# Turning a feed-forward layer's inner rows on VectorE with SBUF transfers instead of on TensorE

## The chip, the cores and the metric

The kernel runs on one core of one Trainium2 chip. The metric is the device time of one execution in microseconds. A core has TensorE (PE in the profile, with its weight loads as PEld), VectorE (DVE), ScalarE (ACT), GpSimd (POOL) and SyncE (SP), each with an instruction queue of its own, and 16 DMA engines that all queues share. The engines meet through semaphores only.

## The reference, cut to what matters

Two transformer blocks run one after the other on 256 tokens of width 1024, in float32. Each holds two feed-forward layers (FFNs) with an inner width of 2816, four in all, around a token mixer. Only the FFNs matter here:

```python
def swiglu(h, w_gu, w_down):
    g, u = jnp.split(h @ w_gu, 2, axis=-1)
    return (jax.nn.silu(g) * u) @ w_down

x = x + 0.5 * swiglu(rmsnorm(x, ffn1_norm[i]), ffn1_wgu[i], ffn1_wdown[i])
```

The second block also computes nine modulation rows from a vector `c` and a matrix `w_ada` of 1024 by 9216. The kernel computes them beside the first three FFNs.

## The kernel before, in words

**Weights.** All weights pass through a ring of eight units of 128x1024 float32 (`raw`). SP loads a unit as soon as PE has used the one that held its slot (`load_unit`, L513). ACT rounds it to a high part `w_hi` (L636) and DVE writes what is left, `w_lo` (L1151), over the raw data. A product is then three matmuls: high by high, low by high, high by low. `Stream.to(n)` in the ACT and DVE programs says how far the splits have to be before the next step of that engine; each runs in its own written order, and a wait holds up everything behind it.

**An FFN** (`ffn_part`, one on ACT at L771, one on DVE at L1358, one on PE at L2111) has an up part of 44 units from `up` and a down part of 22 units from `dn`. The up part is cut into 11 blocks (`UPB`) of 256 inner columns, four units each. Block `j` gives, for each of the two token tiles `t`, 256 gate and 256 up columns in one PSUM bank `acc(t, j % 2)`. ACT takes silu of the gate half into `sg`, DVE multiplies it with the up half into `hid` (L1383, L1386), tokens on partitions. PE may start block `j` only when the product of block `j - 2` is done, as it overwrites its banks.

**The turn.** The down part needs the inner columns on partitions. `turn_hidden` (L2176) turns one block with four PE transposes (L2182) into PSUM bank 4 or 5, one or two units behind the end of the block. ACT copies the bank rounded into `hid_hi` (`hidden_hi`, L800), DVE writes the rest into `hid_lo` (`hidden_lo`, L1404). Both hold all 22 chunks of 128 inner columns. Row unit `k` of the down part multiplies chunk `k` (`row_unit`, L1982; the first two in `first_down`, L2160, split by column halves so that the last block's product has time; the last four in `last_rows` or `last_halves`).

**Beside it**, in the first three FFNs, POOL loads pieces of `w_ada` into a ring of three (`ada`), and DVE adds them up (`ada_products`, L1422); `fold_mods` (L1435) and `sum_mods` (L2185) finish the rows.

Of the kernel before, what the change touches and what calls it, by code (L numbers as in the profile page):

```python
# [25 lines left out]
P = 128  # L26
# [102 lines left out]
def two_blocks(nc, A, consts, out):  # L129
    ctx = ExitStack()  # L130
    with ctx:
# [84 lines left out]
        hid_lo, _, e = place("hid_lo", [P, FC, S], F32R, e)  # L216
# [3 lines left out]
        hid, _, END = place("hid", [P, 2, T, HALF], F32, e)  # L220
# [68 lines left out]
        def acc(t, s):  # L289
            return ps[:, 2 * t + s, :]  # L290

# [125 lines left out]
        FFN = ["f0", "f1", "f2", "f3"]  # L417

# [93 lines left out]
        def _(sp):  # L512
# [11 lines left out]

            xs = A["x"][0].rearrange("(t p) d -> p t d", p=P)
# [4 lines left out]
            for u in range(XQ, NU):  # L530
                load_unit(u)
# [99 lines left out]
        def _(act):  # L631
# [139 lines left out]
            def ffn_part(f):  # L771
                up, dn = ffn[f]
                for j in range(UPB):
# [3 lines left out]
                    if j == 1 and f == 0:  # L777
                        act.wait_ge(sem("par_ready"), 1)
# [11 lines left out]
                w.to(dn + 5)  # L790
                hidden_hi(f, UPB - 1)
# [8 lines left out]
            def hidden_hi(f, j):  # L800
                act.wait_ge(sem("hid_turned"), f * UPB + j + 1)
                act.activation(hid_hi[:, 2 * j:2 * j + 2, :].rearrange("p c n -> p (c n)"), ps[:, 4 + j % 2, :], ACT.Copy)\
                   .then_inc(sem("hid_hi_ready"), 1)
# [109 lines left out]
            act.wait_ge(sem("gain0_ready"), 1)  # L913
# [232 lines left out]
        def _(dve):  # L1146
# [211 lines left out]
            def ffn_part(f):  # L1358
                up, dn = ffn[f]
                for j in range(UPB):  # L1360
                    w.to(up + 4 * j + 6)
                    if f == 0 and j == 1:

                        dve.wait_ge(sem("par_turned"), 1)
                        dve.tensor_copy(par[:, :, :].rearrange("p c r -> p (c r)"), ps[:, 7, 0:KC * NROW]).then_inc(sem("par_ready"), 1)
# [5 lines left out]
                    if j >= 1:  # L1371
                        hidden_lo(f, j - 1)
                    take_mods(FFN[f], j - 1)
                    if f < 3:
                        ada_products(ADA_F * f + ADA_AT[j], ADA_AT[j + 1] - ADA_AT[j])
                    if j < UPB - 1:
                        w.to(up + 4 * j + 8)
                    for t in range(T):
                        dve.wait_ge(sem("silu_ready"), 2 * (f * UPB + j) + t + 1)
                        if j >= 2:  # L1380
                            dve.wait_ge(sem("hid_turned"), f * UPB + j - 1)
                        if f < 2:
                            i = dve.scalar_tensor_tensor(hid[:, j % 2, t, :], acc(t, j % 2)[:, HALF:], rstd[:, t:t + 1],  # L1383
                                                         sg[:, j % 2, t, :], ALU.mult, ALU.mult)
                        else:
                            i = dve.tensor_tensor(hid[:, j % 2, t, :], sg[:, j % 2, t, :], acc(t, j % 2)[:, HALF:], ALU.mult)  # L1386
# [4 lines left out]
                hidden_lo(f, UPB - 1)  # L1391
                for n in range(4):
                    if f < 3:
                        ada_products(ADA_F * f + ADA_AT[UPB] + 2 * n, 2)
                    w.to(dn + 8 + 3 * n)
                    if n == 1:
                        take_mods(FFN[f], UPB)
                if f < 3:
                    gate_lo(f)
                w.to(dn + 20)  # L1400
# [3 lines left out]
            def hidden_lo(f, j):  # L1404
                dve.wait_ge(sem("hid_hi_ready"), f * UPB + j + 1)
                dst, hf = (b[:, 2 * j:2 * j + 2, :].rearrange("p c n -> p (c n)") for b in (hid_lo, hid_hi))
                dve.tensor_tensor(dst, ps[:, 4 + j % 2, :], hf.bitcast(F32), ALU.subtract).then_inc(sem("hid_lo_ready"), 1)
# [192 lines left out]
            dve.wait_ge(sem("gain0_turned"), 1)  # L1600
            dve.tensor_copy(gain0[:, :], ps[:, 1, 0:KC]).then_inc(sem("gain0_ready"), 1)
            dve.wait_ge(sem("gain0_ready"), 1)
# [327 lines left out]
        def _(pe):  # L1930
# [180 lines left out]
            def ffn_part(f, late=None):  # L2111
                up, dn = ffn[f]
                for j in range(UPB):
# [5 lines left out]
                    for i in range(4):  # L2119
# [3 lines left out]
                        if f == 0 and j == 0 and i == 3:  # L2123
# [4 lines left out]
                            ins.then_inc(sem("par_turned"), 1)  # L2128
                        if j >= 1 and i == (2 if j == 1 else 1):
                            turn_hidden(f, j - 1)  # L2130
                        if i == 3:
                            sum_mods(FFN[f], j)
                for k in range(FC - SKEW):
                    if k == 2:
                        turn_hidden(f, UPB - 1)
                    if f == 1 and k == 8:

                        pe.wait_ge(sem("pin_landed"), 16)
                        pe.wait_ge(sem("hid_lo_ready"), f * UPB + UPB)
# [4 lines left out]
                    pe.wait_ge(sem("hid_lo_ready"), f * UPB + k // 2 + 1)  # L2144
# [5 lines left out]
                    if k == 4:  # L2150
# [3 lines left out]
                pe.wait_ge(sem("hid_lo_ready"), f * UPB + UPB)  # L2154
# [5 lines left out]
            def first_down(f, u):  # L2160

                for n in (1, 0):
                    if n == 0:
                        pe.wait_ge(sem("hid_ready"), f * UPB + UPB)
# [10 lines left out]

            def turn_hidden(f, j):  # L2176
                pe.wait_ge(sem("hid_ready"), f * UPB + j + 1)
                if j >= 2:
# [447 lines left out]
```

## Time and profile before

| | us |
|---|---|
| median of three runs | 1354.86 |
| lowest and highest run | 1354.81, 1355.17 |
| the profiled execution, known by its span from first to last instruction | 1354.2 |
| PE busy in it | 1339.0 |
| DVE busy | 930.6 |
| ACT busy | 749.4 |

The profile is one execution. Busy time is the time in which an engine had an instruction running; matmuls overlap, so the sum of their durations is above the busy time. The page cuts the span into 40 slices of 34 us. The first FFN's blocks run from 12 to 136 us and its down part to 199, the second FFN from 425 to 624, the third from 650 to 844 and the fourth from 1168 to 1348.

### The profile page before, as it was taken

To read this page: it belongs to the slowest core of one execution; us is meant where nothing else is said; L and a number is where in the kernel's file an instruction comes from. 1 tells how busy PE (TensorE), PEld (TensorE's weight loads), DVE (VectorE), ACT (ScalarE), POOL (GpSimd) and SP (SyncE) were. 2 spreads that over 40 slices of the span, in tenths; PEclk is the share of its full clock that TensorE was granted. 3 is DMA by queue.
4 is the path that set the end of the run, shared out by engine and by line. 5 is a ranking of instruction groups with operands and counts; after the bars stand their busy time and mean duration, and the time that the engine had idled before them with its cause. 6 is when DMAs were issued, how large, how long until landed. Compare 5 with 4: busy or idle time off the path is not lost.

```text
span 1354.2 us, 17190 instructions
## 1 busy us (share of the span) xinstructions
PE 1339.0 (99%) x6599; PEld 1117.7 (83%) x6599; DVE 930.6 (69%) x1334; ACT 749.4 (55%) x1169; POOL 67.2 (5%) x132
## 2 busy tenths in 40 slices
PE   9999999999999999999999999999999999999998
PEld 6888888888888888888788888889988888788886
DVE  6677867856656777877767787678866455755553
ACT  6444448567864544446845444766457664744442
POOL 3100100000000000010000010100000000000000
PEclk9999999999999999999999999999999999999999
DMA  9888866543376678885577885665544355556662
GB/s 282 290 262 277 310 199 190 167 117 108 100 243 195 214 252 272 289 288 167 168 245 250 279 290 150 202 173 159 168 140 112 108 172 169 166 180 184 187 190 88
DMA packets 167057, 270.89 MB, mean 200 GB/s; under 512 B 14242, under 2 KB 114826, under 8 KB 166976
## 3 DMA queue, kind: packets, MB, share of 16 engines
q1 hardware_dynamic: 154240, 226.66, 53.8%
q0 software_dynamic: 12576, 43.06, 9.5%
q8 instruction: 53, 0.87, 0.3%
q14 instruction: 28, 0.23, 0.0%
q10 hardware_dynamic: 160, 0.07, 0.0%
HBM read 268.66 MB, written 1.05 MB: 199 GB/s over the span
## 4 chain that ended last, share of the span: by engine, by line
PE 94%; DVE 3%; ACT 1%; DMA 1%; issue 0%; POOL 0%; DVEq 0%; SPq 0%; ACTq 0%
PE ps L1982 25%; PE ps L1947 16%; PE ps L1949 16%; PE ps L1948 16%; PE ps L2171 2%; PE ps L1961 1%; PE ps L2182 1%; PE ps L1962 1%; PE ps L1963 1%; PE ps L2065 1%; PE ps L2067 1%; PE ps L2066 1%; PE ps L2488 1%; PE ps L1997 1%; PE ps L2086 1%; PE ps L2255 1%
## 5 line engine op out<-in xcount | busy, mean ns | idle before, releaser
L1151 DVE TENSOR_TENSOR w_lo<-raw,w_hi 128x1024 fp32r<-128x1024 f32 (+2 forms) x431 | 515.1, 1214 | 249.1 <-ACT w_hi L636 246.9
L636 ACT ACTIVATE w_hi<-raw 128x1024 fp32r<-128x1024 f32 (+2 forms) x431 | 448.5, 1054 | 330.5 <-DMA raw<-in_ffn_wgu_dram 92.8
L1947 PE MATMUL ps<-w_hi,a_hi 128*128 128x512 f32 (+1 forms) x976 | 390.5, 400 | 1.1 <-DVE w_lo L1151 0.8
L1949 PE MATMUL ps<-w_hi,a_lo 128*128 128x512 f32 (+1 forms) x976 | 379.5, 389 | 0.0
L1948 PE MATMUL ps<-w_lo,a_hi 128*128 128x512 f32 (+1 forms) x976 | 378.5, 388 | 0.0
L1949 PEld LDWEIGHTS ps<-w_hi,a_lo 128*128 128x128 f32 x976 | 183.3, 188 | 38.8
L1947 PEld LDWEIGHTS ps<-w_hi,a_hi 128*128 128x128 f32 x976 | 183.6, 188 | 36.1 <-DVE w_lo L1151 1.0
L1948 PEld LDWEIGHTS ps<-w_lo,a_hi 128*128 128x128 f32 x976 | 183.8, 188 | 34.6
L1982 PE MATMUL ps<-w_hi,hid_hi 128*128 128x512 f32 x300 | 93.5, 393 | 0.0
L1982 PE MATMUL ps<-w_lo,hid_hi 128*128 128x512 f32 x300 | 92.5, 390 | 0.0
L1982 PE MATMUL ps<-w_hi,hid_lo 128*128 128x512 f32 x300 | 92.5, 390 | 0.0
L1422 DVE SCALAR_TENSOR_TENSOR acc_m<-ada,csil,acc_m 128x1024 f32<-128x1024 f32 x63 | 80.7, 1281 | 5.9 <-DMA ada<-in_w_ada_dram 2.4
L1982 PEld LDWEIGHTS ps<-w_hi,hid_lo 128*128 128x128 f32 x300 | 56.3, 188 | 11.9
L1982 PEld LDWEIGHTS ps<-w_lo,hid_hi 128*128 128x128 f32 x300 | 56.3, 188 | 11.8
L1982 PEld LDWEIGHTS ps<-w_hi,hid_hi 128*128 128x128 f32 x300 | 55.4, 188 | 10.8
L549 POOL DMA_DIRECT2D ada<-in_w_ada_dram x72 | 38.1, 530 | 440.1 <-DVE acc_m L1422 273.4
L1961 PE MATMUL ps<-a_hi,w_hi 128*128 128x256 f32 x160 | 45.9, 287 | 0.0
L1982 PE MATMUL ps<-w_hi,a_hi 128*128 128x512 f32 x144 | 45.4, 396 | 0.5 <-DVE a_lo L1355 0.5
L1963 PE MATMUL ps<-a_lo,w_hi 128*128 128x256 f32 x160 | 45.3, 283 | 0.0
L1962 PE MATMUL ps<-a_hi,w_lo 128*128 128x256 f32 x160 | 45.3, 283 | 0.0
L1982 PE MATMUL ps<-w_lo,a_hi 128*128 128x512 f32 x144 | 44.4, 390 | 0.0
L1982 PE MATMUL ps<-w_hi,a_lo 128*128 128x512 f32 x144 | 44.4, 390 | 0.0
(433 smaller groups left out, 1640.4 us busy)
## 6 DMA issues: line engine op xcount, KB each, us to landing
raw<-in_ffn_wgu_dram SPq DMA_DIRECT2D x176, 256.0 KB, 4.2
raw<-in_w_in_dram SPq DMA_DIRECT2D x88, 512.0 KB, 3.7
raw<-in_w_gu_dram SPq DMA_DIRECT2D x176, 256.0 KB, 3.3
ada<-in_w_ada_dram POOLq DMA_DIRECT2D x72, 512.0 KB, 5.4
raw<-in_ffn_wdown_dram SPq DMA_DIRECT2D x44, 512.0 KB, 4.6
raw<-in_w_dn_dram SPq DMA_DIRECT2D x44, 512.0 KB, 4.3
raw<-in_w_in_dram SPq DMA_DIRECT2D x36, 256.0 KB, 3.1
raw<-in_w_out_dram SPq DMA_DIRECT2D x16, 512.0 KB, 4.1
```

Source lines behind the costliest of these rows:

```text
L549: pool.dma_start(ada[:, i % 3, :], w_ada[k, :, m * D:(m + 1) * D]).then_inc(sem(f"ada_landed{i % 3}"), 16)
L636: act.activation(w_hi[:, u % RING, 0:nk * n], raw[:, u % RING, 0:nk * n], ACT.Copy).then_inc(hi_ready, 1)
L1151: dve.tensor_tensor(w_lo[:, u % RING, 0:nk * n], raw[:, u % RING, 0:nk * n], w_hi[:, u % RING, 0:nk * n].bitcast(F32), ALU.subtract).then_ ...
L1422: ins = dve.scalar_tensor_tensor(acc_m[:, m % 2, :], ada[:, i % 3, :], csil[:, k:k + 1], acc_m[:, m % 2, :], ALU.mult, ALU.add)
L1947: pe.matmul(dst(t)[:, 0:n], a[0], slot(u, w_hi, kk, n), start=kc == 0, stop=False)
L1948: pe.matmul(dst(t)[:, 0:n], a[0], slot(u, w_lo, kk, n), start=False, stop=False)
L1949: i = pe.matmul(dst(t)[:, 0:n], a[1], slot(u, w_hi, kk, n), start=False, stop=kc == KC - 1)
L1961: pe.matmul(dst, hi, a_hi[:, kc, :], start=kc == 0 and q % 2 == 0, stop=False, skip_group_check=True)
L1962: pe.matmul(dst, lo, a_hi[:, kc, :], start=False, stop=False, skip_group_check=True)
L1963: i = pe.matmul(dst, hi, a_lo[:, kc, :], start=False, stop=kc == KC - 1, skip_group_check=True)
L1982: i = pe.matmul(ps[:, bank + 2 * t + n, :], a[x_], slot(u, w_, 0, D, 512 * n, 512 * (n + 1)), start=kc == 0 and x_ == 0 and w_ is w_hi, st ...
L2171: i = pe.matmul(ps[:, 2 * t + n, :], a[x_], slot(u + k, w_, 0, D, 512 * n, 512 * (n + 1)), start=k == 0 and x_ == 0 and w_ is w_hi, stop=F ...
```

## The change

PE's transposes of the inner rows are gone, with `turn_hidden` and its four calls. A turn of 128x128 is made in two steps instead. DVE transposes the 32x32 pieces of a whole block in one instruction (`turn_blocks`, right behind the product that writes `hid`), into `turned_even` or `turned_odd`, two blocks to a buffer. Then 16 transfers from SBUF to SBUF (`gather_hidden`) bring the pieces to their partitions. They are issued by SP between its weight loads: two per unit for the first four groups of two blocks, four per unit for the last two groups. They land in rows of `hid_lo` that are not written yet (`gathered`); for the last two groups these are the rows of the first eight chunks, which PE has used by then, since the unit load just ahead of the transfers waits for it.

`hidden_hi` and `hidden_lo` work on a group of two blocks instead of one, from SBUF instead of PSUM, and rearrange the pieces as they write. They stand at blocks 5, 7 and 9 and at three places of the down part. `hid` has one buffer instead of two. In the last block the `ada_products` move from ahead of the product to behind the transpose, and one `sum_mods` from row unit 4 to 6. Three pairs of semaphores share one name (`params_...`) without a change in order.

```diff
@@ memory
         hid_hi, _, e = place("hid_hi", [P, FC, S], F32R, ARENA)
-        hid_lo, _, e = place("hid_lo", [P, FC, S], F32R, e)
+        hid_raw, HR0, _ = place("hid_raw", [P, FC * S], F32, e)
+        hid_lo, _, e = place("hid_lo", [P, FC, S], F32R, HR0)
...
-        hid, _, END = place("hid", [P, 2, T, HALF], F32, e)
+        hid, _, e = place("hid", [P, 2, T, P], F32, e)
+        turned_even, _, END = place("turned_even", [P, 4, 2, P], F32, e)
+        turned_odd, _, _ = place("turned_odd", [P, 4, 2, P], F32, KD0)
...
+        def gathered(m):
+            at = 4 * S * (m + 1 if m < HGROUPS - 2 else m - HGROUPS + 2)
+            return hid_raw[:, at:at + min(4, FC - 4 * m) * S]
+        def by_piece(v, m):
+            return v[:, 4 * m:min(4 * m + 4, FC), :].rearrange("p c (t n) -> p (c t) n", t=T).rearrange("p b (i u) -> p b i u", u=32)
@@ SP
+            def gather_hidden(f, m, part, parts):
+                n = min(2, UPB - 2 * m)
+                if part == 0:
+                    sp.wait_ge(sem("blocks_turned"), f * UPB + min(2 * m + 2, UPB))
+                dst = gathered(m).rearrange("p (i b n) -> p i b n", i=4, b=n)
+                for k in range(16 // parts * part, 16 // parts * (part + 1)):
+                    i, q = k // 4, k % 4
+                    sp.dma_start(dst[32 * q:32 * q + 32, i], turned(m)[32 * i:32 * i + 32, q, 0:n]).then_inc(sem(f"gathered{m % 2}"), 16)
+            gather_at = {}
+            for f in range(4):
+                at = ffn[f][0] + RING + 11
+                for m in range(HGROUPS):
+                    parts = 8
+                    if m >= HGROUPS - 2:
+                        parts = 4
+                        at = ffn[f][1] + RING + 4 * (m - HGROUPS + 3)
+                    for part in range(parts):
+                        gather_at[at] = (f, m, part, parts)
+                        at += 1
...
             for u in range(XQ, NU):
+                if u in gather_at:
+                    gather_hidden(*gather_at[u])
                 load_unit(u)
@@ ACT
-                    if j >= 1:
-                        hidden_hi(f, j - 1)
+                    if j >= 5 and j % 2 == 1:
+                        hidden_hi(f, (j - 5) // 2)
...
-                w.to(dn + 5)
-                hidden_hi(f, UPB - 1)
+                w.to(dn + 6)
+                hidden_hi(f, HGROUPS - 3)
+                w.to(dn + 14)
+                hidden_hi(f, HGROUPS - 2)
...
+                w.to(dn + 18)
+                hidden_hi(f, HGROUPS - 1)
...
+            def hidden_hi(f, m):
+                act.wait_ge(sem(f"gathered{m % 2}"), 256 * (HGROUPS // 2 * f + m // 2 + 1))
+                act.activation(by_piece(hid_hi, m), gathered(m).rearrange("p (i b u) -> p b i u", i=4, u=32), ACT.Copy).then_inc(sem("hid_hi_ready"), 1)
@@ DVE
-                    if f < 3:
+                    if f < 3 and j < UPB - 1:
                         ada_products(ADA_F * f + ADA_AT[j], ADA_AT[j + 1] - ADA_AT[j])
...
                     i.then_inc(sem("hid_ready"), 1)
+                    turn_blocks(f, j)
+                    if f < 3 and j == UPB - 1:
+                        ada_products(ADA_F * f + ADA_AT[j], ADA_AT[j + 1] - ADA_AT[j])
...
+            def turn_blocks(f, j):
+                dve.wait_ge(sem("hid_ready"), f * UPB + j + 1)
+                before = HGROUPS // 2 * f + j // 4
+                if j % 2 == 0 and before > 0:
+                    dve.wait_ge(sem(f"gathered{j // 2 % 2}"), 256 * before)
+                dve.transpose(turned(j // 2)[:, :, j % 2, :].rearrange("p q (b u) -> p q b u", u=32),
+                              hid[:, :, :, :].rearrange("p c t (q u) -> p q (c t) u", u=32)).then_inc(sem("blocks_turned"), 1)
@@ PE
-                        if j >= 1 and i == (2 if j == 1 else 1):
-                            turn_hidden(f, j - 1)
...
-                    if k == 2:
-                        turn_hidden(f, UPB - 1)
...
-                    pe.wait_ge(sem("hid_lo_ready"), f * UPB + k // 2 + 1)
+                    pe.wait_ge(sem("hid_lo_ready"), HGROUPS * f + k // 4 + 1)
...
-                    if k == 4:
+                    if k == 6:
                         sum_mods(FFN[f], UPB)
...
-            def turn_hidden(f, j):
-                pe.wait_ge(sem("hid_ready"), f * UPB + j + 1)
-                if j >= 2:
-                    pe.wait_ge(sem("hid_lo_ready"), f * UPB + j - 1)
-                for c in range(2):
-                    for t in range(T):
-                        i = pe.transpose(ps[:, 4 + j % 2, c * S + t * P:c * S + (t + 1) * P], hid[:, j % 2, t, c * P:(c + 1) * P], ident)
-                i.then_inc(sem("hid_turned"), 1)
```

## Rows read from the trace of the kernel before

**Rows 1.** The page's busy times (us, share, instructions) and the clock by slices.

```profile
PE 1339.0 (99%) x6599; PEld 1117.7 (83%) x6599; DVE 930.6 (69%) x1334; ACT 749.4 (55%) x1169; POOL 67.2 (5%) x132
PEclk9999999999999999999999999999999999999999
```

**Rows 2.** The chain that ended last, by engine.

```profile
PE 94%; DVE 3%; ACT 1%; DMA 1%; issue 0%; POOL 0%; DVEq 0%; SPq 0%; ACTq 0%
```

**Rows 3.** Groups by line, PE: count | busy us, mean ns | idle before.

```profile
L2182 PE MATMUL ps<-const,hid 128*128 128x128 f32 x176 | 26.4, 272 | 0.0
```

**Rows 4.** Timeline of PE, fourth FFN: start us, us, line, operation, count.

```profile
1190.80 0.60 PE L2182 MATMUL ps<-const,hid 128*128 128x128 f32 x4
1191.16 0.48 PE L1947 MATMUL ps<-w_hi,a_hi 128*128 128x512 f32 x1
...
1239.69 0.39 PE L1948 MATMUL ps<-w_lo,a_hi 128*128 128x512 f32 x1
...
1247.40 0.39 PE L1949 MATMUL ps<-w_hi,a_lo 128*128 128x512 f32 x1
...
1282.06 0.48 PE L1947 MATMUL ps<-w_hi,a_hi 128*128 128x512 f32 x1
```

**Rows 5.** Groups by line and form, DVE and ACT: count | busy, mean ns | idle.

```profile
L1435 DVE STREAM_TRANSPOSE ps<-acc_m 128x1024 f32<-128x1024 f32 x6 | 7.5, 1250 | 0.0
L1407 DVE TENSOR_TENSOR hid_lo<-ps,hid_hi 128x512 fp32r<-128x512 f32 x44 | 30.2, 686 | 10.9 <-ACT hid_hi L802 10.9
L802 ACT ACTIVATE hid_hi<-ps 128x512 fp32r<-128x512 f32 x44 | 25.9, 589 | 30.1 <-PE ps L2182 30.1
L636 ACT ACTIVATE w_hi<-raw 128x1024 fp32r<-128x1024 f32 x426 | 445.7, 1060 | 330.5 <-DMA raw<-in_ffn_wgu_dram 92.8 <-DMA raw<-in_w_gu_dram 74.7 <-DMA raw<-in_w_dn_dram 47.0
```

**Rows 6.** Stretches: PE, PEld, DVE, ACT, POOL busy us, PEclk, DMA share, GB/s.

```profile
150.00:170.00 20.00, 20.00 (x91) 16.60 (x90) 15.16 (x18) 7.43 (x7) 1.59 (x3) 1.00 0.92 330
...
500.00:520.00 20.00, 20.00 (x92) 16.55 (x91) 13.02 (x15) 9.22 (x13) 2.11 (x4) 1.00 0.84 261
520.00:540.00 20.00, 20.00 (x94) 16.48 (x93) 18.75 (x23) 10.31 (x14) 2.12 (x4) 1.00 0.81 266
...
1200.00:1220.00 20.00, 20.00 (x94) 16.55 (x93) 10.83 (x12) 9.40 (x13) 0.00 (x0) 1.00 0.59 184
```

**Rows 7.** DMA issues: engine, operation, count, KB each, median us to landing.

```profile
raw<-in_ffn_wgu_dram SPq DMA_DIRECT2D x176, 256.0 KB, 4.2
...
qb<-Frow POOLq DMA_DIRECT2D x1, 16.0 KB, 2.3
```

**Rows 8.** Timeline of SP, first FFN: one unit's two loads, the next's first.

```profile
59.49 0.37 SPq L522 DMA_DIRECT2D raw<-in_ffn_wgu_dram  x1
59.90 0.47 SPq L523 DMA_DIRECT2D raw<-in_ffn_wgu_dram  x1
62.21 0.37 SPq L522 DMA_DIRECT2D raw<-in_ffn_wgu_dram  x1
```

**Rows 9.** Timeline of PE, first FFN: hand-over to the down part.

```profile
136.35 0.39 PE L2171 MATMUL ps<-w_hi,hid_hi 128*128 128x512 f32 x1
...
139.07 0.39 PE L2171 MATMUL ps<-w_hi,hid_hi 128*128 128x512 f32 x1
...
142.15 0.71 PE L1982 MATMUL ps<-w_hi,hid_hi 128*128 128x512 f32 x2
```

**Rows 10.** Timeline of DVE, the same hand-over and down part.

```profile
133.78 2.67 DVE L1422 SCALAR_TENSOR_TENSOR acc_m<-ada,csil,acc_m 128x1024 f32<-128x1024 f32 x2
...
137.06 0.88 DVE L1383 SCALAR_TENSOR_TENSOR hid<-ps,rstd,sg 128x256 f32<-128x256 f32 x2 [0.61 <-ACT sg L788]
...
140.28 3.49 DVE L1151 TENSOR_TENSOR w_lo<-raw,w_hi 128x1024 fp32r<-128x1024 f32 x3
...
173.20 2.36 DVE L1151 TENSOR_TENSOR w_lo<-raw,w_hi 128x1024 fp32r<-128x1024 f32 x2 [0.94 <-ACT w_hi L636]
176.61 1.22 DVE L1151 TENSOR_TENSOR w_lo<-raw,w_hi 128x1024 fp32r<-128x1024 f32 x1
```

More of the change, by code:

```diff
@@ L290, in acc, with turned @@
             return ps[:, 2 * t + s, :]
+        def turned(m):
+            return turned_odd if m % 2 else turned_even
+        def gathered(m):
[3 more added lines that the diff above has]
+            return v[:, 4 * m:min(4 * m + 4, FC), :].rearrange("p c (t n) -> p (c t) n", t=T).rearrange("p b (i u) -> p b i u", u=32)
         def wide(t):
@@ L1370, in ffn_part @@
                         dve.tensor_copy(maskD[:, :], const[:, C_D:C_D + P]).then_inc(sem("mask_ready"), 1)
-                    if j >= 1:
-                        hidden_lo(f, j - 1)
+                    if j >= 5 and j % 2 == 1:
+                        hidden_lo(f, (j - 5) // 2)
                     take_mods(FFN[f], j - 1)
-                    if f < 3:
+                    if f < 3 and j < UPB - 1:
                         ada_products(ADA_F * f + ADA_AT[j], ADA_AT[j + 1] - ADA_AT[j])
@@ L1379, in ffn_part @@
                         dve.wait_ge(sem("silu_ready"), 2 * (f * UPB + j) + t + 1)
[L1380 to L1381 removed]
+                        if f + j > 0:
+                            dve.wait_ge(sem("blocks_turned"), f * UPB + j)
+                        dst, gate, up_rows = hid[:, :, t, :], *(b.rearrange("p (c n) -> p c n", n=P) for b in (sg[:, j % 2, t, :], acc(t, j % 2)[:, HALF:]))
                         if f < 2:
[L1383 to L1384 removed]
+                            i = dve.scalar_tensor_tensor(dst, up_rows, rstd[:, t:t + 1], gate, ALU.mult, ALU.mult)
                         else:
[L1386 removed]
+                            i = dve.tensor_tensor(dst, gate, up_rows, ALU.mult)
                     i.then_inc(sem("hid_ready"), 1)
+                    turn_blocks(f, j)
+                    if f < 3 and j == UPB - 1:
+                        ada_products(ADA_F * f + ADA_AT[j], ADA_AT[j + 1] - ADA_AT[j])
                     if f < 3 and j in (6, 10):
@@ L1394, in ffn_part @@
                         ada_products(ADA_F * f + ADA_AT[UPB] + 2 * n, 2)
+                    if n == 0:
+                        w.to(dn + 6)
+                        hidden_lo(f, HGROUPS - 3)
                     w.to(dn + 8 + 3 * n)
+                    if n == 2:
+                        hidden_lo(f, HGROUPS - 2)
                     if n == 1:
@@ L1399, in ffn_part @@
                     gate_lo(f)
+                w.to(dn + 18)
+                hidden_lo(f, HGROUPS - 1)
                 w.to(dn + 20)
@@ L1402, in ffn_part, with hidden_lo @@
                 w.to(dn + FC + (1 if f == 2 else 2))
[L1404 to L1407, printed above, removed]
+            def turn_blocks(f, j):
[5 more added lines that the diff above has]
+                              hid[:, :, :, :].rearrange("p c t (q u) -> p q (c t) u", u=32)).then_inc(sem("blocks_turned"), 1)
+            def hidden_lo(f, m):
+                dve.wait_ge(sem("hid_hi_ready"), HGROUPS * f + m + 1)
+                if m >= 1:
+                    dve.wait_ge(sem("hid_lo_ready"), HGROUPS * f + m)
+                dve.tensor_tensor(by_piece(hid_lo, m), gathered(m).rearrange("p (i b u) -> p b i u", i=4, u=32), by_piece(hid_hi, m).bitcast(F32), ALU.subtract)\
+                   .then_inc(sem("hid_lo_ready"), 1)
             def ada_products(i0, n):
@@ L2352, in _ @@
             pe.wait_ge(sem("gain0_landed"), 16)
-            pe.transpose(ps[:, 1, 0:KC], grow8[:, :], ident[0:KC, 0:KC]).then_inc(sem("gain0_turned"), 1)
+            pe.transpose(ps[:, 1, 0:KC], grow8[:, :], ident[0:KC, 0:KC]).then_inc(sem("params_turned"), 1)
             turn("f0", x, (0,))
```

29 lines of the change are left out of this document (11 added, 18 removed).

## The prediction

> **What bounds the kernel now.** I read the page's busy times first. PE is busy for 1339.0 of 1354.2 us, DVE for 69% and the granted clock is full in every slice [rows 1], so 15 us of PE idle is all that any other engine costs today. The chain that ended last says the same by another road: 94% of the span is PE work, 3% DVE, 1% a DMA [rows 2]. The reader should take from these two that an instruction taken off PE is worth its place on PE, as long as nothing behind it becomes late; and that busy time on DVE, ACT or the DMA engines costs nothing until it makes PE wait. The profiled span is 1354.2 us and the median of the three runs 1354.86, so 0.7 us lie around the span; I work in the span and add them back.
>
> **The part that is taken off PE.** The transposes of the inner rows stand on one line, 176 of them, 44 groups of four (11 blocks in each of four FFNs), mean 272 ns, 26.4 us busy [rows 3]. Neither 26.4 nor 176 x 272 ns is their price, since matmuls overlap. The price is read from starts. In the second block's last FFN, where nothing but the block's own work runs, the first matmul behind one group of transposes starts at 1191.16 and the one behind the group eight blocks later at 1282.06 [rows 4]: 90.90 us, 11.363 a block. A block is 48 matmuls of 512 columns, and 34 undisturbed ones take from 1239.69 to 1247.40 [rows 4], 0.2267 us each, so 48 take 10.88. One group of four transposes costs 0.48 us of PE, with the slow first matmul behind it included. 44 x 0.484 = 21.3 us. PE never idles ahead of them (idle 0.0 [rows 3]), so no stall is hidden in this number. Their weight loads go with them.
>
> **What is added on DVE.** Each block gets one blockwise transpose of 128x512. The nearest row is the same operation on 128x1024 into PSUM, 1250 ns [rows 5]: half of it is 0.63 us, my value; the upper bound is the whole 1.25, if its finer four-dimensional pattern doubled it. It cannot be a gain. 44 x 0.63 = 28 us of DVE. The product that writes `hid` keeps its size. The low part stays one subtraction over the same elements: 44 of 686 ns [rows 5] become 20 of about 1.22 us (a weight unit's low part has the same 128x1024 [rows 10]) and 4 of 0.69, 27 us against 30. The ACT copies likewise: 44 of 589 ns become 20 of about 1.06 (the weights' row) and 4 of 0.59 [rows 5]. ACT is busy for 10.31 us of 20 in the densest stretch [rows 6], and the new waits on it stand behind weight splits whose loads are issued after the gathers.
>
> Does DVE become late? The densest stretch, 520 to 540 us, has 18.75 us of DVE in 20 [rows 6]. Two blocks' transposes add 1.2 (at most 2.3) and PE's faster pace asks for the same in 19.2 us: overfull by 0.8 to 1.9 us for this one stretch; the stretch ahead of it has 13.02 in 20 [rows 6]. The cover is the ring of eight weight units. It is used up only where a unit's low part is written after PE wants it; I check that at its worst place below. The transpose stands behind the product on which PE's next-but-one block waits, not ahead of it. Behind it are queued the low parts of weights for units six to eight ahead.
>
> **What is added on SP and the DMA engines.** A group of two blocks is moved by 16 transfers of 32 rows of 1 KB: 96 transfers an FFN, 384 in all, on SP's queue between weight loads, two to a load in the up part and four in the down part. SP spends 0.37 and 0.47 us on a unit's two loads and comes back 2.72 us later for the next [rows 8]; two more make about 1.7 us, and in the down part one load and four gathers about 2.3. It fits, because they are issued in the time in which SP waits for the next ring slot. The one new wait on SP is for the second block's transpose. It stands three units (8.2 us) behind the end of that block on PE; the product ends 1.6 us after a block where nothing delays it [rows 9, 10], the transpose 0.63 later, and a pair of `w_ada` products ahead of it would add 2.67 [rows 10]: 2 to 5 us. Behind this wait hang all weight loads.
>
> On the DMA engines: in the last FFN, with no loads of `w_ada` about, 184 GB/s of 1 KB rows take a share of 0.59 [rows 6]. 0.59 x 16 engines x 1024 B / 184 GB/s = 52.5 ns a row of 1 KB. Two gathers are 64 rows, 64 x 52.5 / 16 = 0.21 us of all engines per unit of 2.72, a share of 0.08. No row of before shows a gather of this shape; the nearest moves 16 KB from SBUF to SBUF and lands in 2.3 us, sooner than the 256 KB loads' 4.2 [rows 7], so I take the same price per row as from HBM and double it for the upper bound. With 0.8 to 0.9 busy in the FFNs that also load `w_ada`, the engines come close to full but not over, but for one stretch: 150 to 170 us stands at 0.92 [rows 6], and there the last two groups go, 1024 rows of at most 1 KB in about 22 us: 3.4 us of engine time (6.7 at the double price) against 0.08 x 22 = 1.8 free. Loads get later by 1.6 us (4.9) there.
>
> **The tightest place** is the down part of the first FFN. PE starts it at 136.35 and its second half pass at 139.07 [rows 9]. That pass needs the last block's product, which ends at 137.06 + 0.88 = 137.94 [rows 10]. The change keeps it there, since it moves two products of `w_ada` (2.67 us, at 133.78 [rows 10]) from ahead of it to behind the transpose. They then stand ahead of the low part of unit 4: 141.5 today (the first of three at 140.28 [rows 10]) becomes 141.5 + 2.67 + 0.63 = 144.8; PE asks for it at 142.15 + 2 x 2.72 = 147.6 [rows 9]. It holds by 2.8 us. At the far end the last group must be ready when PE reaches row unit 18, at 142.15 + 16 x 2.72 = 185.7, less the 0.5 that PE gains here. The low part of unit 19 ends today at 176.61 + 1.22 = 177.8 [rows 10]. Added ahead of it: 0.63 transpose, 2 x 1.22 low parts less the 0.69 that goes, 1.6 from the DMA, and the last low part itself, 0.69: 177.8 + 4.7 = 182.5, 2.7 us early. With both upper bounds (0.62 and 3.3 more) it is 186.4, a stall of 1.2 us. Unit 17 is safe: ready at 174.4 [rows 10], wanted at 182.9. So nothing gets late at my values; no stall eats the 21.3.
>
> **The sum.** Span 1354.2 - 21.3 = 1332.9, with the 0.7 around it 1333.6 us.
>
> **The rivals.**
>
> *A, full gain*, 1333.6: PE's low idle, the cover of 8.5 us at unit 17 and the free time on SP speak for it.
>
> *B, part of it given back*: the mechanism works, but in the three FFNs with `w_ada` the last gathers or a DVE that is over nine tenths busy make PE wait in the down part. The bounds above give 1.2 us an FFN; with the hand-over of unit 4 late as well, by the 2 us that a late `w_ada` load could add, some 3 us: 3 x 1.2 to 3 x 3 = 4 to 9 us, 1337 to 1343. For it speak 0.92 of the DMA engines and 18.75 of 20 us of DVE [rows 6]; against it that both last one stretch only.
>
> *C, the weight stream becomes the bound* in the three FFNs with `w_ada`, which then keep their old pace: only the fourth gains, 11 x 0.484 = 5.3 us, 1349.5. Against it: ACT and DVE run eight units ahead, and 0.8 to 0.9 of the DMA engines leaves the 0.08.
>
> *D, slower*: the gathers hold SP's queue one after another, so that weights stand behind them. Taken to the end with the landing of 2.3 us [rows 7], two gathers and a unit's loads (0.59 x 2.72 = 1.6) need 6.2 us where PE wants a unit every 2.72. 3.5 us late per unit over 32 units, less the cover of 8.5 us, is 103 us an FFN and 411 in all: 1745. It decides from the point where it eats 21.3 us, 5.3 an FFN: (8.5 + 5.3) / 32 = 0.43 us late per unit, that is (2.72 + 0.43 - 1.6) / 2 = 0.77 us of the queue for each gather, against 0.11 by rows. Against it: a unit's two loads land 4.2 us after issue [rows 7], yet two are issued every 2.72 us [rows 8], so what lies between issue and landing does not hold the queue. The Trainium skill speaks for D: its page "DMA: Bandwidth & Descriptors" gives a fixed cost of about 2.0 us for a DMA (section Anatomy of one DMA) and advises to coalesce, as transfers under 64 KB are mostly overhead (section Rules for kernel authors); these are of 32 KB. Were that cost paid in series, its 2.08 us a gather would give an estimate of about 1690. The trace agrees with it as a delay (2.3 us to landing [rows 7]) and speaks against it as an occupation.
>
> *E*, that the change doesn't do what it says, would need the transposes still on PE; their function is deleted, so it has no chance of its own.
>
> **How the numbers follow.** A 0.79, B 0.13, C 0.03, D 0.05. The likeliest is A, 1333.6. The lower end is 1331.5: nothing but the 44 groups leaves PE, and a few tenths of idle around them may go too. The upper end takes in B, 1343. C and D, 0.08 in all, stay outside. Faster by over 0.2% (2.7 us, about what a measurement of this kernel can tell from no change) are A, B and C, 0.95; of D, 0.01 lies about its point of decision, within 0.2%, and 0.04 beyond it, slower.
>
> **What would show it.** The transposes' line is gone from PE and a block takes 10.88 us between like matmuls, not 11.36. DVE shows 44 stream transposes of 0.6 to 0.7 us. 384 transfers with `turned_even` or `turned_odd` as source land in 2 to 5 us, and the DMA share of the last FFN rises from 0.6 to 0.7. PE's idle time stays near 15 us; if it grows in the down parts of the first three FFNs, ended by the low part of `hid` or of the weights, it is B; if waits on weight loads run through whole FFNs, it is C or D, told apart by the FFN without `w_ada`. A block of over 11 us with PE never idle would make the price of 0.484 wrong.

## The result: 1345.9 us, faster by 9.0 us where 21.3 were forecast

The changed kernel takes 1345.86 us (1345.79 to 1346.17), the kernel before 1354.84 beside it; the ratio is 0.9933 [0.9919, 0.9947]. The forecast, 1333.6 with a range up to 1343.0, asked for 0.9843. The gain has the right sign and less than half its size.

The profile page of the changed kernel: busy times, clock by slices, the chain's first line, in the order of [rows 1, 2].

```profile
PE 1322.7 (98%) x6423; PEld 1103.4 (82%) x6423; DVE 955.6 (71%) x1358; ACT 746.8 (56%) x1149; POOL 67.2 (5%) x132
PEclk9999989999999999999999999999999999999999
PE 93%; DVE 3%; ACT 2%; issue 1%; DMA 1%; SPq 0%; DVEq 0%; POOL 0%; ACTq 0%
```

PE is busy for 16.3 us less, but the span of 1344.0 us holds 21.3 us of PE idle where 15.2 stood before, and one slice lost the full clock. So 5.0 us of the price did not come off PE's busy time, and 6.1 us of it became waiting.

Did the transposes cost what was said? The timeline of PE in the last FFN, two like matmuls eight blocks apart:

```profile
1180.03 0.39 PE L2010 MATMUL ps<-w_hi,a_hi 128*128 128x512 f32 x1
...
1267.07 0.39 PE L2010 MATMUL ps<-w_hi,a_hi 128*128 128x512 f32 x1
```

87.04 us, 10.88 a block, against 11.363 in [rows 4]. The saving is there to the last hundredth. It is there in the other FFNs too: from the first matmul of this line (L1947 before) to the first one of the down part, all four are shorter by 4.8 to 4.9 us, with ten turns in between. So it is lost elsewhere. The waits of PE put one line at the top (us in total, times, longest):

```profile
PE ps L2245 <- issue: 6.8, 3, 3.4
```

L2245 is the gate: behind row unit 14 of the first three down parts, PE sums the modulation row that gates the FFN (`sum_mods`), as a product with `m_hi` and `m_lo`. `m_lo` is written by DVE (`gate_lo`, L1441 before, L1504 after). In DVE's list it stands behind the low parts of the weights up to unit 18 of the down part (in both kernels), four units beyond the place where PE asks for it. So weights that land late hold it up although it does not need them. The timeline of PE in the first and the third FFN:

```profile
171.75 0.61 PE L2045 MATMUL ps<-w_hi,hid_lo 128*128 128x512 f32 x2
175.74 0.77 PE L2245 MATMUL ps<-m_hi,onesr 128*128 128x512 f32 x1 [3.37 <-issue]
...
177.58 1.05 PE L2045 MATMUL ps<-w_hi,hid_hi 128*128 128x512 f32 x2
...
818.64 0.47 PE L2245 MATMUL ps<-m_hi,onesr 128*128 128x512 f32 x1 [2.01 <-issue]
...
819.68 1.06 PE L2045 MATMUL ps<-w_hi,hid_hi 128*128 128x512 f32 x2
```

and of DVE in the first:

```profile
163.80 1.23 DVE L1194 TENSOR_TENSOR w_lo<-raw,w_hi 128x1024 fp32r<-128x1024 f32 x1 [0.68 <-ACT w_hi L676]
164.94 1.22 DVE L1469 TENSOR_TENSOR hid_lo<-hid_raw,hid_hi 128x1024 fp32r<-128x1024 f32 x1
...
174.42 1.22 DVE L1504 TENSOR_TENSOR m_lo<-acc_m,m_hi 128x1024 fp32r<-128x1024 f32 x1
```

PE starts 0.1 us after `m_lo` is written, here and in the other two FFNs (a wait of 1.42 us in the second). The profile names no releaser ("issue"); the times do. Behind the first and the third wait a pair of row matmuls takes 1.05 us, not 0.61: the clock fell. The same stretch by windows (PE, PEld, DVE, ACT, POOL busy, granted clock, DMA share, GB/s), with half a microsecond inside the first wait and one window of the last FFN:

```profile
150.00:160.00 10.00, 10.00 (x47) 8.31 (x46) 9.16 (x13) 2.12 (x2) 1.59 (x3) 1.00 1.04 346
160.00:170.00 10.00, 10.00 (x46) 8.29 (x45) 7.55 (x8) 4.13 (x4) 0.00 (x0) 1.00 0.87 283
170.00:180.00 10.00, 6.63 (x21) 5.05 (x20) 9.03 (x10) 7.37 (x8) 0.00 (x0) 0.72 0.55 202
180.00:190.00 10.00, 10.00 (x43) 8.20 (x43) 3.85 (x4) 2.12 (x2) 0.54 (x1) 0.94 0.56 177
...
174.50:175.00 0.50, 0.00 (x0) 0.00 (x0) 0.50 (x1) 0.50 (x2) 0.00 (x0) 0.50 0.94 324
...
1200.00:1220.00 20.00, 20.00 (x90) 16.57 (x89) 11.82 (x15) 10.43 (x13) 0.00 (x0) 1.00 0.69 213
```

0.28 and 0.06 of 10 us are 3.4 us lost to the clock at the first wait, the equivalent of 6.8 us at half of 2.4 GHz; behind the third it stood at half for 3.4 us, 1.7 lost. But the clock was at half from 174.5 on, 1.3 us before the first wait ended, and 0.6 of the 5.1 us cost nothing beside the wait. The waits' 6.8 and the clock's other 4.5 make 11.3 us, all of the missing 12.3 but 1.0.

The kernel before, at the same gate in the three FFNs, by its timelines of PE

```profile
177.90 0.40 PE L2197 MATMUL ps<-m_hi,onesr 128*128 128x512 f32 x1
...
603.00 0.47 PE L2197 MATMUL ps<-m_hi,onesr 128*128 128x512 f32 x1
...
825.01 0.40 PE L2197 MATMUL ps<-m_hi,onesr 128*128 128x512 f32 x1
```

and of DVE:

```profile
175.48 1.22 DVE L1441 TENSOR_TENSOR m_lo<-acc_m,m_hi 128x1024 fp32r<-128x1024 f32 x1
...
600.54 1.23 DVE L1151 TENSOR_TENSOR w_lo<-raw,w_hi 128x1024 fp32r<-128x1024 f32 x1 [3.88 <-ACT w_hi L636]
601.69 1.22 DVE L1441 TENSOR_TENSOR m_lo<-acc_m,m_hi 128x1024 fp32r<-128x1024 f32 x1
...
821.53 1.22 DVE L1441 TENSOR_TENSOR m_lo<-acc_m,m_hi 128x1024 fp32r<-128x1024 f32 x1
```

`m_lo` was ready at 176.7, 602.9 and 822.7, which is 1.2, 0.1 and 2.3 us ahead of the gate. PE takes 0.1 us behind a release, as above, so what it had to spare (its cover) was 1.1 us in the first FFN, nothing in the second and 2.2 in the third. The profile before showed this, and the prediction did not count it.

SyncE in the first down part of the changed kernel (start, us, line):

```profile
155.47 2.41 SPq L549 DMA_DIRECT2D hid_raw<-turned_odd  x4
157.92 0.58 SPq L535 DMA_DIRECT2D raw<-in_ffn_wdown_dram  x1
158.54 2.41 SPq L549 DMA_DIRECT2D hid_raw<-turned_odd  x4
160.99 0.58 SPq L535 DMA_DIRECT2D raw<-in_ffn_wdown_dram  x1
```

A load every 3.07 us, and PE uses a unit in 2.72. The other prices: DVE's groups (count, busy, mean ns, idle before), then the DMA issues (count, KB each, median us to landing).

```profile
L1462 DVE STREAM_TRANSPOSE turned_even<-hid 128x512 f32<-128x512 f32 x24 | 17.1, 712 | 0.8
L1469 DVE TENSOR_TENSOR hid_lo<-hid_raw,hid_hi 128x1024 fp32r<-128x1024 f32 x20 | 24.4, 1218 | 0.0
```

```profile
raw<-in_ffn_wdown_dram SPq DMA_DIRECT2D x44, 512.0 KB, 6.2
hid_raw<-turned_even SPq DMA_DIRECT2D x192, 32.0 KB, 4.5
hid_raw<-turned_odd SPq DMA_DIRECT2D x64, 16.0 KB, 3.9
```

### The profile page after: what moved, and what is told of

Read it like the earlier page. It is cut to its first block, busy times and chain, and to the rows that moved or that the text cites. A ratio compares the mean times of both kernels' runs of the same rounds, so it can differ in the third digit from the quotient of the medians.

```text
span 1344.0 us, 17245 instructions
## 1 busy us (share of the span) xinstructions
PE 1322.7 (98%) x6423; PEld 1103.4 (82%) x6423; DVE 955.6 (71%) x1358; ACT 746.8 (56%) x1149; POOL 67.2 (5%) x132
## 3 DMA queue, kind: packets, MB, share of 16 engines
HBM read 268.66 MB, written 1.05 MB: 201 GB/s over the span
## 4 chain that ended last, share of the span: by engine, by line
PE 93%; DVE 3%; ACT 2%; issue 1%; DMA 1%; SPq 0%; DVEq 0%; POOL 0%; ACTq 0%
PE ps L2045 25%; PE ps L2010 16%; PE ps L2012 16%; PE ps L2011 16%; PE ps L2228 2%; PE ps L2024 1%; PE ps L2025 1%; PE ps L2026 1%; PE ps L2128 1%; PE ps L2536 1%; PE ps L2130 1%; PE ps L2129 1%; PE ps L2060 1%; PE ps L2149 1%; PE ps L2303 1%
## 5 line engine op out<-in xcount | busy, mean ns | idle before, releaser
L2010 PE MATMUL ps<-w_hi,a_hi 128*128 128x512 f32 (+1 forms) x976 | 386.3, 396 | 0.7 <-DVE w_lo L1194 0.4
```

Source lines behind the costliest of these rows:

```text
L2010: pe.matmul(dst(t)[:, 0:n], a[0], slot(u, w_hi, kk, n), start=kc == 0, stop=False)
```

## The experiments

**Theory G**: what was lost is the wait at the gate and the clock behind it. Four kernels take it apart.

**The sum moved.**

```diff
-                    if k == 14:
+                    if k == 16:
                         sum_mods(FFN[f], UPB + 1)
```

> The changed kernel with one edit: PE sums the gate row behind row unit 16 of the down part instead of 14. Theory G (the gate): all that was lost is PE's wait for the low part of the gate row (m_lo) at this one place in the first three FFNs, 3.4, 1.4 and 2.0 us, and the stretches at half clock that follow two of them (6.8 and 3.4 us, 5.1 us lost). Two row units are 5.4 us later, so no wait is left: the clock stays whole, 1333.6 to 1335. Rival S (the stream): DVE and the DMA engines are late altogether, the gate only shows it first; PE then waits just behind, on row units 16 to 21 or in the last rows, and the time stays above 1340.

1333.99 us, ratio 0.9841 [0.9827, 0.9856]. In the timelines of DVE and of PE the low part starts at 174.03 and PE sums 2.1 us after its end, at 177.36; in the others 4.2 and 2.7 us after.

```profile
174.03 1.22 DVE L1504 TENSOR_TENSOR m_lo<-acc_m,m_hi 128x1024 fp32r<-128x1024 f32 x1
```

```profile
177.36 0.40 PE L2245 MATMUL ps<-m_hi,onesr 128*128 128x512 f32 x1
```

No wait, no fall of the clock in an FFN: 11.9 us came back, and this kernel is the fastest of the study. It still makes all the transfers and all the steps on DVE, so these cost next to nothing but at the gate.

**The same move in the kernel before**, as the control.

> The kernel before, with the gate's sum on TensorE two row units later (behind row unit 16 instead of 14), nothing else. Control for the first experiment: there the same move gave back 11.9 us to the changed kernel. Theory G (the gate's low part was the wait that took the gain, and in the kernel before it was covered by 1.2, 0.1 and 2.3 us): nothing waits there in the kernel before, so the move is worth nothing: 1354.8 us, between 1353.5 and 1356. Rival (the move helps for a reason of its own, for instance a better mix of the sum with the row blocks): 1343 to 1350, that is several us faster than the kernel before as well.

1355.06 us, ratio 1.0 [0.9991, 1.001]. The move has no worth of its own.

**The wait filled.** Six matmuls that nobody reads, ahead of PE's wait:

```diff
                     if m % 3 == 2:
+                        busy(6, 5)
                         pe.wait_ge(sem("gate_lo"), m // 3 + 1)
```

> The changed kernel with six idle-filling bf16 matmuls of 512 columns on PE (1.4 us, into a free PSUM bank) ahead of the wait for the gate row in the first three FFNs. Nothing gets ready sooner. If the half-clock stretches come from PE's idle time, then idle of 2.0, 0 and 0.6 us is left, the clock falls after none or one of them, and the time drops by the 5.1 us of lost clock: 1340 to 1342.5. If the clock has another cause, it stays at 1345.9.

1344.15 us (1342.05 to 1345.29), ratio 0.9916 [0.9900, 0.9933]: 1.7 us gained, outside both expectations. They take 1.5 us, and in the first FFN PE idles 2.2 us more behind them (timeline of PE):

```profile
172.07 1.47 PE L2155 MATMUL ps<-maskD,identb 128*128 128x512 bf16 x6
175.75 0.50 PE L2246 MATMUL ps<-m_hi,onesr 128*128 128x512 f32 x1 [2.21 <-DVE m_lo L1504]
```

There the clock fell as well, for 3.4 us; in the third FFN 0.3 us of idle was left and it didn't fall. One stretch of 3.4 us at half clock was left where 10.2 us had been, but the filling was too short to tell the two losses apart. It has one use: the releaser that "issue" hid is now named, `m_lo`.

**The gate late in the kernel before.** `gate_lo` makes the same low part three times.

```diff
+                for _ in range(2):
+                    then(dve.tensor_tensor(m_lo[:, :], acc_m[:, (3 * f + 2) % 2, :], m_hi[:, :].bitcast(F32), ALU.subtract))
                 dve.tensor_tensor(m_lo[:, :], ...).then_inc(sem("gate_lo"), 1)
```

> The kernel before with VectorE computing the gate's low part three times over instead of once (the same value, the last one releases TensorE), 2 x 1.22 us and two short waits more, some 2.6 us, in each of the first three FFNs. No transposes are taken out, no transfer is added. Theory G: TensorE, which had 1.2, 0.1 and 2.3 us to spare there, now waits about 1.4, 2.5 and 0.3 us in the three FFNs, 4.2 us; the clock drop that followed a wait of 2.0 us and more in the changed kernel adds 1.7 to 3.4 us behind the second: 1358.5 to 1363, middle 1360.5. Rival (the loss came with the transfers or with VectorE's transposes, and the gate's wait only showed it): 1354.9, since 7.8 us of VectorE's time, a hundredth of its idle time, would not be felt.

1357.93 us (1355.85 to 1361.39), ratio 1.0025 [1.0015, 1.0035]: slower by 2.8, less than expected and more than the rival's nothing. PE waits 0.59, 0.33 and 0.49 us, of a delay of 2.5, and no clock falls, so the cover was 1.9, 2.2 and 2.0 us in this execution, where I had counted on 1.2, 0.1 and 2.3. These waits are 1.4 of the 2.8 us; the profile does not show where the rest went, in a kernel whose runs lie 5.5 us apart. In the profile before, a unit landed late ahead of the second gate (3.88 us of idle in DVE's rows above). A cover read from one execution is good to about 2 us, no better.

**Why does the low part come late?** Two readings: PE comes sooner and DVE doesn't (as I first thought), or what the change adds holds DVE back. Two kernels are mirror images. The first takes three of the four transposes off the kernel before and adds nothing:

```diff
-                for c in range(2):
-                    for t in range(T):
+                for c in range(1):
+                    for t in range(1):
```

> The kernel before with one of the four transposes of a group left on TensorE; the other three quarters of the turned block are not computed (whatever stood there is taken), and nothing comes in their place: no transfer, no VectorE step, the same copies. 132 of 176 transposes gone: 44 x 3 x 0.121 us = 16.0 us if each is worth the same on TensorE. Theory P (the price is TensorE's pitch of 0.121 us a transpose, and the gate waits only because VectorE and the landings got later): VectorE's list follows TensorE, the low part of the gate comes sooner with it, 1339 to 1340.5. Theory P' (TensorE alone, 4.1 us sooner at the gate, outruns the low part whatever else is added, since what VectorE does ahead of it is paced by the table products and their landing): stalls of up to 2.9, 4.0 and 1.8 us with the clock behind them, 1345 to 1350.

1341.30 us, ratio 0.9899 [0.9885, 0.9914]. The first gate in the timelines of PE and DVE:

```profile
173.38 0.40 PE L2197 MATMUL ps<-m_hi,onesr 128*128 128x512 f32 x1
```

```profile
169.84 1.22 DVE L1441 TENSOR_TENSOR m_lo<-acc_m,m_hi 128x1024 fp32r<-128x1024 f32 x1
```

PE comes 4.5 us sooner to it, DVE 5.6, and PE waits at none of the three: theory P, though the time is 0.8 us above its range. The 13.8 us are less than 16.0. With 21.7 for all four (1355.69 - 1333.99 in the first experiment), the one left costs (21.7 - 13.8) / 44 = 0.18 us a group and the three 13.8 / 132 = 0.10 each: a group has a price for being there at all, if the two kernels differ in nothing else that costs time.

The second makes all that the change adds, with PE's work put back:

```diff
+                        if j >= 1 and i == (2 if j == 1 else 1):
+                            turn_nothing(j - 1)
...
+            def turn_nothing(j):
+                for q in range(4):
+                    pe.transpose(ps[:, 4 + j % 2, q * P:(q + 1) * P], ident, ident)
```

> The changed kernel with four transposes a block put back on TensorE, of a constant into a bank that nobody reads, at the places where the kernel before had its own: all that the change adds, without what it takes off TensorE. Theory G (nothing that is added costs time in itself; the loss is that TensorE comes sooner to a gate whose low part does not): TensorE is back at the old pace, so 21.3 us come back, and the stalls at the gate are gone or small, as TensorE gets there 5.2, 4.5 and 8.5 us later in all: 1354.5 to 1356.5, about the time of before. Rival H (the added work costs TensorE its 12 us wherever it runs, by contention or on VectorE): 1345.9 + 21.3 = 1367.

1371.42 us, ratio 1.0116 [1.0100, 1.0132]: rival H, and a bit beyond its 1367. At the old pace PE waits longer at the gates, 6.1, 1.8 and 3.2 us. Timelines of PE and of DVE:

```profile
183.71 0.76 PE L2253 MATMUL ps<-m_hi,onesr 128*128 128x512 f32 x1 [6.11 <-issue]
```

```profile
182.40 1.22 DVE L1504 TENSOR_TENSOR m_lo<-acc_m,m_hi 128x1024 fp32r<-128x1024 f32 x1
```

Here the reading with which I had begun falls: DVE's list and the loads follow PE's pace, since PE frees the slots. What is lost is lost by what was added ahead of the gate, at either pace.

**Which of the added things?** First, the last two groups' transfers left out (their pieces are read where the transpose put them):

```diff
-                for m in range(HGROUPS):
+                for m in range(HGROUPS - 2):
                     parts = 8
```

> The changed kernel without the 32 transfers an FFN that move the last two groups of blocks; the copies and low parts read the turned pieces where they lie, so these chunks are wrong, and every other instruction is the same. If the late landing of the weights behind these transfers (unit 15 of the down part lands some 9 us after its slot is free, 5 us before the change) is the greater part of the gate's lateness, m_lo is 2.5 to 4 us sooner and the waits all but vanish: 1334 to 1337. If DVE's own added work (its transposes and low parts) is what makes the gate late, nothing changes: 1345 to 1346.

1336.72 us, ratio 0.9860 [0.9843, 0.9876]. `m_lo` starts at 170.30 in the first FFN, 4.1 us sooner, and PE does not wait there; 0.6 us are left in the second, 2.6 in the third with a fall of the clock. DVE's line, and PE's wait (us in total, times, longest):

```profile
170.30 1.22 DVE L1514 TENSOR_TENSOR m_lo<-acc_m,m_hi 128x1024 fp32r<-128x1024 f32 x1
```

```profile
PE ps L2255 <- issue: 3.2, 2, 2.6
```

The profiled execution is the slowest of the four (1338.74; the others 1334.01 to 1338.05).

**The low part of `hid` that stands ahead of the gate put behind it** (`hidden_lo(f, HGROUPS - 2)`, 1.22 us):

> The changed kernel with DVE's low part of the group of blocks 8 and 9 (1.22 us) moved from ahead of the gate row's low part to behind it. Theory G: m_lo is ready 1.22 us sooner in each of the first three FFNs, waits 2.1, 0.2 and 0.8 us, the third half-clock stretch goes: 1345.9 - 3.7 - 1.7 = 1340.5, up to 1342.2 if the clock still falls. Rival S: no change beyond 1 us, since the weight units behind it are late as well.

1340.51 us, ratio 0.9898 [0.9878, 0.9918]; PE waits 2.6, 1.5 and 1.0 us. The time is the one forecast, but partly by luck: the waits are 5.0 us in sum where 3.1 were expected, and the clock stood at half for 3.4 us where 6.8 were. One run in four took 1346.0. With both:

> The changed kernel without the transfers of the last two groups (their pieces are read where the transpose left them, so these chunks hold values in the wrong order), and with the low part of unit 4 of the down part computed behind the gate's: the two single experiments together. Each alone left a wait: without the transfers 0.6 us in the second and 2.6 us in the third FFN, with the low part moved 2.6, 1.5 and 1.0. If the two are separate delays of the same chain of VectorE, they add: the third FFN is left with 2.57 - 1.22 = 1.35 us or less, the other two with none, no clock drop, 1334 to 1335.5. If the third FFN's delay has another source (the w_ada chunks' landing, say), it stays at 2.0 us or more with the clock drop, 1336 to 1337.

1334.64 us, ratio 0.9850 [0.9836, 0.9865], no wait at any gate. The third FFN went from 2.6 us to none, more than the 1.22; single executions differ by a microsecond or two here. What else the change adds on DVE ahead of the gate, the block's transpose of 0.71 us, was not tried by itself.

**Do the transfers hurt as bytes, or as instructions, or because their landing is waited for?** The same kernel with the transfers put back, unread (the diff is that of the quarter; the whole transfers have 32 for 8):

```diff
+                    rows = 8 if m >= HGROUPS - 2 else 32
+                    sp.dma_start(dst[32 * q:32 * q + rows, i], turned(m)[32 * i:32 * i + rows, q, 0:n]) ...
```

> The changed kernel with all transfers of the last two groups issued as they are, but read by nobody: copies and low parts of these chunks take the pieces where the transpose left them (so they hold values in the wrong order), and only the last group's copy, behind the gate, still waits for the transfers to be over. Against the kernel without these transfers (1336.7 us, gate's low part at 170.3 us in the first FFN) it tells what the transfers cost by being there. Theory L (they share the DMA engines with the weights, whose units land later and push VectorE's list back): the gate's low part comes at 173 to 174.5 us again, TensorE waits 2 to 3.4 us in the first FFN, 1342 to 1346. Rival W (what came late was the copy that waits for the gathered pieces at row unit 14, and with it the low part ahead of the gate): 1336 to 1338, as without them.

> As the last one, but each of these transfers moves 8 partitions instead of 32: the same 32 DMA instructions an FFN at the same places of SyncE's queue, a quarter of the bytes. Theory L (bytes on the DMA engines): most of the loss goes, the gate's low part at 170.3 to 171.5 us in the first FFN, 1336.5 to 1339. Rival Q (the instructions on SyncE's queue hold the loads behind them): as with the whole transfers, 1342 to 1346. Under rival W both runs stay at 1336 to 1338.

and with the same bytes in 8 instructions an FFN instead of 32:

```diff
+                if m >= HGROUPS - 2:
+                    sp.dma_start(dst[:, part], turned(m)[:, part, 0:n]).then_inc(sem("unread"), 16)
+                    return
```

> As the run with all transfers unread (1345.7 us), but the same bytes of the last two groups go in 4 transfers of 128 partitions a group instead of 16 of 32: 8 DMA instructions an FFN on SyncE's queue instead of 32 (the pieces land in other places than they should, and nobody reads them). So far the gate's low part of the first FFN ended at 170.3 us without these transfers, 172.8 with all instructions and a quarter of the bytes, 176.3 with all of both; and SyncE, with four transfers ahead of each load, issues the loads 3.08 us apart where TensorE asks for one every 2.72. If the two prices add (2.5 us for the instructions, 3.5 for the bytes), it ends at 173.8 to 174.5 now, and TensorE waits some 1.5 to 2 us there: 1339 to 1342.5. If the instructions are the whole of it (late issue, and a quarter of the bytes was only a lighter form of it), 170.3 to 171.5 and 1336 to 1338.5. If the bytes are the whole of it, 175.5 to 176.5 and 1343.5 to 1346.

In that order 1345.71 us (0.9929 [0.9912, 0.9946]), 1337.89 (0.9877 [0.9855, 0.9899]) and 1338.78 (0.9894 [0.9869, 0.9918]). Unread, the transfers cost all that the change lost, so it isn't the wait for their landing (W falls). The first gate in the timelines of PE, of these three kernels in turn:

```profile
176.39 0.47 PE L2259 MATMUL ps<-m_hi,onesr 128*128 128x512 f32 x1 [3.90 <-issue]
```

```profile
172.94 0.47 PE L2259 MATMUL ps<-m_hi,onesr 128*128 128x512 f32 x1 [0.81 <-issue]
```

```profile
173.63 0.47 PE L2262 MATMUL ps<-m_hi,onesr 128*128 128x512 f32 x1 [1.48 <-issue]
```

The gate's low part ends 0.1 us ahead of each: at 176.3, 172.8 and 173.5, against 171.5 without transfers. So in the first FFN the instructions with a quarter of the bytes cost 1.3 us, the bytes in few instructions 2.0, both 4.8, more than the sum. The medians say the same: 1.2, 2.1 and 9.0 us above the kernel without these transfers. (My last expectation set 170.3, a start, beside ends; with the right 171.5 its two prices would have been 1.3 for the instructions and 3.5 for the bytes. Neither their sum nor either cause alone came out.) With few instructions SyncE issues a load as often as PE asks, every 2.72 us:

```profile
144.74 0.33 SPq L542 DMA_DIRECT2D raw<-in_ffn_wdown_dram  x1
145.11 0.53 SPq L555 DMA_DIRECT2D hid_raw<-turned_even  x1
147.46 0.33 SPq L542 DMA_DIRECT2D raw<-in_ffn_wdown_dram  x1
```

My reading, argued and not shown, is that the two act on one chain: a load that is issued late and then shares full DMA engines (1.04 above) lands late twice. What the runs show is what either is worth. PE's waits at the three gates, of these kernels in turn (us in total, times, longest):

```profile
PE ps L2259 <- issue: 8.6, 3, 3.9
```

```profile
PE ps L2259 <- issue: 2.3, 3, 1.2
```

```profile
PE ps L2262 <- issue: 3.3, 3, 1.5
```

Taking off either saves 6.3 or 5.3 us of waiting, and the one half-clock stretch of the first (3.4 us, 1.7 lost) goes too; so each gives back 7 to 8 us of the 9 that leaving the transfers out gives. The profiles are single executions: in the third FFN the kernel without these transfers waited 2.6 us and the three with them 2.3, 1.2 and 1.0, in another order than in the first. One run in four of the last two kernels took 1343.6 and 1345.0. How the 4.8 us divide is not settled beyond that.

## Why the prediction was wrong, step by step

- **PE's price: right.** 0.484 us a group, 21.3 us in all (its own rows, unrounded, give 0.478 and 21.0); 10.88 us a block were measured, and 21.7 us when the gate is out of the way.
- **DVE's terms: right.** 0.71 us a transpose for 0.63, 1.22 a low part as taken. They cost PE next to nothing but through the gate's list. (Two transposes at the upper bound are 2.5 us, not 2.3; nothing rests on it.)
- **SyncE: mis-sized, and one of the two that made the low part late.** "One load and four gathers about 2.3" us was worked out from the loads' 0.37 to 0.47. A gather took 0.60 and the load behind it 0.58: 3.07, above PE's 2.72. What "fits" at 2.3 sets the pace at 3.07, for the eight loads ahead of which the last groups go. It did not decide alone: with the same instructions and a quarter of the bytes the kernel took 1337.89 us.
- **The DMA engines: about right as a share, too kind as a delay.** The share of the last FFN rose by 0.10 (0.08 taken); 0.69 x 16 x 1024 B / 213 GB/s = 53.1 ns a row. The gathers landed in 3.9 to 4.5 us, not 2.3, and the low part behind the loads came 4.8 us late, the upper bound of "1.6 us (4.9)": 2.0 us with the bytes in few instructions, the rest with SyncE's lateness on top. The free share that was counted there, 0.08 over 22 us, was an average. The kernel before, in halves of that stretch of [rows 6]:

```profile
150.00:160.00 10.00, 10.00 (x47) 8.31 (x46) 5.83 (x6) 3.19 (x3) 1.06 (x2) 1.00 1.02 393
160.00:170.00 10.00, 10.00 (x46) 8.29 (x45) 9.33 (x14) 4.25 (x4) 0.53 (x1) 1.00 0.82 268
```

For 10 us the engines were full already, without any gather; with the gathers they were as full (1.04) and moved 346 GB/s instead of 393.
- **The step that failed: "the tightest place".** It followed unit 4 and the last groups, DVE's work that PE asks for by unit, and concluded that "nothing gets late". The gate's sum is a PE wait behind row unit 14, ahead of the place that it followed at row unit 18, with covers of 1.1, 0 and 2.2 us in the same profile. The gate's low part stands between the last two lines of [rows 10], at 175.48, and was passed over. Its own delays ahead of that place, 0.63 + 2 x 1.22 - 0.69 + 1.6 = 4.0 us, set against those covers, would have given waits of 2.9, 4.0 and 1.8 us: 8.7, and 1342.3 instead of 1333.6. Measured were 3.4, 1.4 and 2.0; that the sum comes near is in part luck, as a cover moves by 2 us from one execution to another.
- **What no case priced: the clock.** [rows 1] show it full in every slice, and every wait was counted at its own length. Two of the three waits had the clock at half at their end or behind them, which cost 4.5 us beside the waits. That carries 1342 beyond the range's end.
- **The rivals.** B had the place (the down parts of the three FFNs with `w_ada`) but named other waits and 4 to 9 us. C is out: the up parts are as much shorter with `w_ada` about as without. D is out: 384 transfers, and 1333.99 us; a gather took 0.60 us of the queue, under the 0.77 at which D decides for two gathers to a load. On the fixed cost of a DMA, the Trainium skill, page "DMA: Bandwidth & Descriptors", section Anatomy of one DMA, gives about 2.0 us, measured there on DMAs that GpSimd issues. The gathers here, issued by SyncE among weight loads, landed in 3.9 to 4.5. It is a delay, as the prediction said; but 0.60 us of the issuing queue for each is no longer small where four stand ahead of a load.
- **The profiled execution.** 1.8 to 1.9 us lay around the span in the runs of this study, not 0.7, so by that the profile of before was of an execution 1.2 us above the median. This cancels in the sum: full gain, 1333.6 forecast, 1333.99 measured with the gate moved.

## What to carry to other kernels

Before you say that nothing gets late, list every wait of the bound engine in the stretch that receives the new work, also those of side jobs, and set the added delay of the releasing engine against each one's cover, which is only good to a couple of microseconds. Price an issuing queue by what one of the new instructions takes on it, and compare the sum with the pace at which the bound engine asks for loads. When a short wait appears, look for a side job that can simply be asked for later: here two row units were worth 11.9 us, more than the change itself.

## What the runs showed of the hardware that was not expected

TensorE's granted clock fell to half (1.2 GHz) inside or behind short waits, for 3.4 or 6.8 us. Of the waits at the gate in the profiles of this study, none of the 14 between 0.3 and 1.5 us had a fall; of the 11 between 1.8 and 6.1 us nine had one, two (2.3 and 2.5 us) had none. What sets those two apart is not shown. A transfer of 32 KB from SBUF to SBUF took 0.60 us of SyncE's queue, one of 8 KB 0.66 and one of 128 KB 0.53, so here it was the count that filled the queue. The bytes filled the engines: from 160 to 170 us their share was 0.93 with all of the last groups' bytes in 32 instructions an FFN, 0.91 with the same bytes in 8, 0.66 with a quarter of them and 0.65 without.
